# A two-layer trunk on one core: small products spread over more chunks, and the order of work at three seams moved

## The edit

The twelve denominator products of a layer go two to a chunk over six chunks, not three to a chunk over four. The four products that spread the row maxima go into chunks 0, 2, 4 and 6 instead of 2, 3, 4 and 5. The gate transposes go before chunk 6 instead of chunk 2, and the low part of the mixer's operand ahead of the fourth Q slab's work on VectorE. At the layer change three slabs instead of two are run half by half, with the order of ScalarE, VectorE and GpSimd changed to suit. In the one-hot loop one low part moves ahead of the wait for the decoded indices, and the first one-hots ahead of the next low part.

```diff
                 if layer < DEPTH - 1:
-                    for j in (1, 3):
+                    for j in (1, 2):                      # GpSimd: low parts at the layer change
...
                 of_x(0)
-                if not last:
-                    next_layers(2)
-                else:
+                if last:
                     y_out(1)
                 of_x(1)
                 if not last:
                     y_out(1)
+                    next_layers(2)
                     next_layers(3)
...
+                operand_lo(layer, USE_MIX)
                 z_group(layer, Z_Q, (3,))
-                operand_lo(layer, USE_MIX)
...
+                lo_part(layer, U_AT + HOT_AT, 0, 0)
                 dve.wait_ge(ret_mm, layer + 1)
...
                 dve.wait_ge(x_parked, layer * 16 + 16)
-                for j in range(2):
-                    lo_part(layer, U_AT + HOT_AT, 0, j)
...
-                with dve.Fori(0, GROUPS // RING) as g:
+                def turn(g, j, more=True):
+                    add_u(g * RING, j - 2)
+                    lo_part(layer, U_AT + HOT_AT + (j + 2) // RING * RING, g, (j + 2) % RING)
+                    if more:
+                        hot_rows(g * RING + (j + 1))
+
+                hot_rows(0)
+                lo_part(layer, U_AT + HOT_AT, 0, 1)
+                with dve.Fori(0, GROUPS // RING - 1) as g:
                     for j in range(RING):
-                        hot_rows(g * RING + j)
-                        add_u(g * RING, j - 2)
-                        lo_part(layer, U_AT + HOT_AT + (j + 2) // RING * RING, g, (j + 2) % RING)
+                        turn(g, j)
+                for j in range(RING):
+                    turn(GROUPS // RING - 1, j, j < RING - 1)
...
-                x_scaled(0)
-                x_scaled(1)
+                for k in range(2 if last else 4):
+                    x_scaled(k)
                 y_out(1)
-                x_scaled(2)
-                x_scaled(3)
+                for k in range(2 if last else 4, 4):
+                    x_scaled(k)
                 dve.wait_ge(y_mm, layer * 2 + 2)
-                for m in (2, 3):
-                    y_to_x(m)
-                    if last:
-                        dve.wait_ge(x_ffn, layer * X_PARTS + m + 1)
-                    x_scaled(2 * m)
-                    x_scaled(2 * m + 1)
+                y_to_x(2)
+                y_to_x(3)
+                if last:
+                    dve.wait_ge(x_ffn, layer * X_PARTS + 4)
+                for k in range(4, KB):
+                    x_scaled(k)
                 if not last:
-                    lo_part(layer, SLABS, 0, 2)
+                    lo_part(layer, SLABS, 0, 3)
...
                     for half in range(2):
-                        for j in range(2):
+                        for j in range(3):
...
-                wide_group(layer, Z_Q, Z_Q, pre_2, (2,))    # now within the branch of layer 0
...
                 def gates_by_token(k):
-                    if k != 2:
+                    if k != 6:
                         return
...
                 def maxima_to_all(k):
-                    if k < 2 or k >= 2 + LH:
+                    if k % 2:
                         return
-                    h = k - 2
+                    h = k // 2
...
                 def denominators(k):
-                    if k < LH:
-                        h = k
-                        nc.tensor.matmul(ps[:, 6, h:h + 1], s_w[:, h, 0:P], ones[:, 0:1], start=True, stop=True)
-                        nc.tensor.matmul(ps[:, 6, LH + h:LH + h + 1], s_w[:, h, P:T], ones[:, 0:1], start=True, stop=False)
-                        nc.tensor.matmul(ps[:, 6, LH + h:LH + h + 1], s_w[:, h, T:384], ones[:, 0:1],
-                                         start=False, stop=True)
-                    elif k < LH + TB:
-                        b = k - LH
+                    if k < 3 * LH // 2:
+                        for i in (2 * k, 2 * k + 1):
+                            h, part = i // 3, i % 3
+                            at = h if part == 0 else LH + h
+                            nc.tensor.matmul(ps[:, 6, at:at + 1], s_w[:, h, part * P:(part + 1) * P], ones[:, 0:1],
+                                             start=(part < 2), stop=(part != 1))
+                    elif k < 3 * LH // 2 + TB:
+                        b = k - 3 * LH // 2
```

More of the change, by code:

```diff
@@ L1380, in _ @@
                     wide_group(layer, Z_Q, Z_Q, pre_2, (0, 1), pre_chunk)
+                    wide_group(layer, Z_Q, Z_Q, pre_2, (2,))
                 else:
                     for half in range(2):
-                        for j in range(2):
+                        for j in range(3):
                             if half == 0:
```

## What the kernel has to compute

```python
def reference(x, mem, ...):
    for l in range(DEPTH):                                   # DEPTH = 2, SEQ = 256, D_MODEL = 1024
        h = rms_norm(x, g_mix[l])
        x = x + hybrid_mixer(h, w_in[l], ...)                # gated conv || chunkwise mLSTM, 4 heads
        h = rms_norm(x, g_xattn[l])
        x = x + memory_cross_attention(h, rms_norm(mem, g_mem[l]), ...)
        h = rms_norm(x, g_ffn[l])
        x = x + peer_ffn(h, w_pq[l], sub_keys[l], u_experts[l], v_experts[l])
    return rms_norm(x, g_final)

# mLSTM, per chunk of 128 tokens
    m_t = jnp.maximum(inter, jnp.max(D, axis=-1))            # row maxima
    s = jnp.einsum('bhtd,bhsd->bhts', q_, k_) * Dw
    num = jnp.einsum('bhts,bhsv->bhtv', s, v_) + ...
    den = jnp.sum(s, axis=-1) + ...                          # denominators
# PEER: 16384 experts, top 16 for each of 8 heads by product keys
    a = jax.nn.gelu(jnp.einsum('thkd,td->thk', ue, xb), approximate=False)
    return jnp.einsum('thk,thkd->td', g * a, ve)
```

## The kernel as it stood

| | |
|---|---|
| time, median of 3 (lowest, highest) | 2132.78 us (2130.16, 2136.34) |
| the profiled execution's own time | 2134.49 us |
| its span | 2132.4 us |
| TensorE busy (matmuls) | 2106.7 us, 99% |
| VectorE, ScalarE, GpSimd busy | 1639.7, 1142.0, 341.1 us |
| mean granted TensorE clock | 0.994 |
| granted clock, 96 to 108 us, in three windows of 4 us | 0.76, 0.50, 0.88 |
| granted clock, 1068 to 1076 us, in two | 0.86, 0.71 |
| granted clock, 1116 to 1124 us, in two | 0.84, 0.74 |
| granted clock, 1156 to 1164 us, in two | 0.53, 0.62 |

### One profiled run, no edit

One profiled execution on the slowest core, in us unless ns is written; L12 is line 12 of the kernel. 1 busy time (PEld: TensorE's weight loads), 2 busy tenths in 40 slices (PEclk: granted clock), 3 DMA queues, 4 the chain that ended last, 5 costly groups with the idle time before them and its releaser, 6 DMA issues. The chain is left out here.

```text
span 2132.4 us, 43548 instructions
## 1 busy us (share of the span) xinstructions
PE 2106.7 (99%) x13336; PEld 1858.1 (87%) x13336; DVE 1639.7 (77%) x2901; ACT 1142.0 (54%) x1763; POOL 341.1 (16%) x342
## 2 busy tenths in 40 slices
PE   8999999999999999999999999999999999999998
PEld 6898999998888888888878989999988888888886
DVE  7776769989888667777687857699898886666676
ACT  6544544456666554554565445444566665455453
POOL 4010110000000243333330101000000003333332
PEclk9999999999999999999999999999999999999999
DMA  6445557665555877777653454676655558777773
GB/s 226 130 159 168 168 194 231 226 206 187 184 187 187 272 240 242 241 240 243 209 178 119 164 180 164 199 230 225 202 190 184 184 188 282 244 238 242 241 240 129
DMA packets 174222, 435.19 MB, mean 204 GB/s; under 512 B 19504, under 2 KB 85040, under 8 KB 173136
## 3 DMA queue, kind: packets, MB, share of 16 engines
q1 hardware_dynamic: 173520, 430.06, 61.6%
q0 software_dynamic: 640, 4.32, 0.6%
HBM read 397.60 MB, written 36.70 MB: 204 GB/s over the span
## 5 line engine op out<-in xcount | busy, mean ns | idle before, releaser
L822 DVE TENSOR_TENSOR w_lo<-raw,w_hi 128x1024 fp32r<-128x1024 f32 x674 | 835.3, 1240 | 295.5 <-ACT w_hi L766 194.8
L1299 PE MATMUL ps<-act,w_hi 128*128 128x512 f32 x1632 | 598.7, 407 | 0.0
L1659 PE MATMUL ps<-w_hi,act 128*128 128x512 f32 x1936 | 597.1, 389 | 0.9 <-DVE act L1217 0.9
L1300 PE MATMUL ps<-act,w_lo 128*128 128x256 f32 x1632 | 457.0, 280 | 0.0
L1290 PE MATMUL ps<-act,w_hi 128*128 128x256 f32 x2432 | 439.8, 283 | 0.1
L766 ACT ACTIVATE w_hi<-raw 128x1024 fp32r<-128x1024 f32 x248 | 263.1, 1061 | 323.2 <-PE ps L1659 313.4
L1659 PEld LDWEIGHTS ps<-w_hi,act 128*128 128x128 f32 x1936 | 363.5, 188 | 77.3 <-DVE act L1217 1.7
L1290 PEld LDWEIGHTS ps<-act,w_hi 128*128 128x128 f32 x2432 | 380.0, 192 | 0.5 <-DVE act L892 0.4
L1659 PE MATMUL ps<-w_lo,act 128*128 128x512 f32 x968 | 376.6, 389 | 0.0
L1299 PEld LDWEIGHTS ps<-act,w_hi 128*128 128x128 f32 x1632 | 309.4, 190 | 68.0 <-issue 2.7
L1290 PE MATMUL ps<-act,w_lo 128*128 128x256 f32 x1216 | 344.1, 283 | 0.0
(11 more groups left out here) (269 smaller groups left out, 2277.0 us busy)
## 6 DMA issues: line engine op xcount, KB each, us to landing
raw<-slabs SPq DMA_DIRECT2D x680, 512.0 KB, 3.9
h_park<-h_out SPq DMA_DIRECT2D x256, 128.0 KB, 1.7
h_in<-h_park SPq DMA_DIRECT2D x250, 128.0 KB, 3.9
memT<-mem POOLq DMA_DIRECT2D x2, 1024.0 KB, 6.0
skT<-sub_keys POOLq DMA_DIRECT2D x2, 1024.0 KB, 7.9
x_park<-xT SPq DMA_DIRECT2D x2, 1024.0 KB, 5.6
xT<-x_park SPq DMA_DIRECT2D x2, 1024.0 KB, 7.3
xT<-x SPq DMA_DIRECT2D x4, 256.0 KB, 5.4
```

Source lines behind the costliest of these rows:

```text
L822: nc.vector.tensor_tensor(w_lo[:, j].rearrange("p k c -> p (k c)"), raw[:, j, :], w_hi[:, j].rearrange("p k c -> p (k c)").bitcast(FP32), ...
L1299: nc.tensor.matmul(ps[:, j, :], w_hi[:, j, k, :], a[:, :, k, :], start=(k == 0), stop=False)
L1300: last = nc.tensor.matmul(ps[:, j, 0:T], w_lo[:, j, k, :], a[:, 0, k, :], start=False, stop=(k == KB - 1))
L1659: last = nc.tensor.matmul(ps[:, 2 * b + half, :], a[:, j, b * P:(b + 1) * P], w[:, j, 4 * half:4 * half + 4, :].rearrange("p k c -> p (k c)"),
```

## Timing with the edit

Faster: a run takes 0.58% less time than it did.

The changed kernel takes 2120.97 us (median of 5; 2119.07 to 2124.66) where the kernel before took 2132.78 us: a ratio of 0.9942, 95% interval 0.9929 to 0.9955, or about 12 us less. Run again on another chip it took 2122.06 us beside 2136.73 us, a ratio of 0.9932 (0.991 to 0.9954).

The account below looks back on a forecast made before the run. TensorE's lowered clock was taken as the largest term, beside short waits. With the clock kept, 2.2 + 2 + 2 + 6.8 + 1.2 - 0.4, about 14 us, go: 2119 us, range 2114 to 2129.

Parts of the forecast that it names:

- main reason: On TensorE, the largest term is the clock, granted at 0.5 (1.2 GHz) behind denominators and layer 1's row maxima: 5.6 us expected.
- The denominators, put at 6.8 us: Behind the denominators of both layers, half clock loses 3.4 us in layer 1 and as much in layer 0: 6.8 us.
- Two narrow products a chunk keep the clock and three do not: In the denominator chunks, two narrow products a chunk instead of three keep TensorE's full clock: chance 0.65, worth 6.8 us.
- The fear that six chunks in a row are too long: Behind the denominators, six chunks in a row, longer than the head squares' four, might still lower the clock: 2126 us.
- 0.4 us for more chunks broken up: In the denominator stretches, four more chunks are broken up, a cost of 0.4 us taken off the gain.
- The wait for the first one-hots, 2.2 us: Before the first one-hots of the two layers, the 2.6 us wait should nearly vanish: 2.2 us gained.
- The feared loss: In the one-hot loop, VectorE's turn loses its slack: 0.1 us in each of 128 turns, giving about 2139 us.
- The gate waits, 2 us: Waits of 1.6 us before the gate weights and 0.7 us before the gate transposes should go: 2 us.
- The layer change, 2 us: At the layer change, 2.2 us waits and 1.7 us half clock could go, but GpSimd's sums hold TensorE: 2 us.
- The row maxima, 1.2 us: Behind layer 1's row maxima, 1.7 us lost to half clock, chance 0.7 of keeping it; 1.2 us in the sum.

## Afterwards

### Why the prediction was right, and where its sizes were off

The prediction was 2119 us, 2114 to 2129; the kernel took 2120.97 us. Its main reason holds: the greater part of the gain is time that TensorE no longer spends at 1.2 GHz, the lower of its two clock levels. In the profiled pair of executions, 13.2 us apart, TensorE's busy time fell by 9.4 us with the same number of matmuls, and its idle time by 3.8 us. The stretches behind the denominators (the twelve products of one moving column in each layer) and behind the row maxima of layer 1, where nothing waits in either trace, gave 7.4 us of it.

Over several executions the picture is the same, with scatter. On the second chip the mean granted clock went from 0.9955 (11 executions of the kernel before) to 0.999 (every one of six of the changed kernel); 0.0035 x 2136 us is 7.5 us of the 14.7 us between the medians there. One minus the granted clock overstates the loss somewhat, as the denominators below show. The one execution of the kernel before that had 0.999 took 2125.78 us, 3.7 us above the changed kernel's median there: about that much is left for the waits that went. With only the denominators spread in the kernel before, the clock rose from 0.9948 to 0.9969 and the time fell by 4.5 us; with both kinds of small products put back in the changed kernel it took 2126.46 us, some 7.5 us below the kernel before beside it, of which about 3.4 us are a higher mean clock and some 4 us waits.

That the sum came within 2 us owes something to errors that offset each other: in the profiled pair the denominators gave 0.9 us less than put and the gate waits about 0.5 us less; the layer change, the row maxima and the first one-hots gave 0.3 to 0.4 us each more, and the 0.4 us taken off did not come.

- **The denominators, put at 6.8 us.** The step that was mis-sized. Each of the two stretches lost 2.9 us in the profiled execution, not the 3.4 us got from one minus the granted clock: 5.9 us in all. And the falls of one execution were taken as those of every execution, which they are not: the denominators alone gained 4.5 us in the kernel before, and put back in the changed kernel they left 2123.89 us, a ratio of 0.9945 to the kernel before beside it, where the changed kernel had 0.9942 and, run again, 0.9932: 0.6 to 2.8 us. A fall also differs in length: with the denominators put back, the one in layer 0 cost 1.5 us, and layer 1 had none.
- **Two narrow products a chunk keep the clock and three do not.** This was the prediction's reason, at 0.65. The outcome was right, the reason too narrow. Of the changed kernel's eleven executions ten had a mean clock of 0.999 and one 0.998. Three in a row, in every second chunk, kept it as well: 0.999 in four of four executions, 2120.82 us. And three a chunk in four chunks running, or all twelve in a block, lowered it in some executions only. In these runs the spread over the stretch counts, and what it changes is the chance of a fall. The fear that six chunks in a row are too long was unfounded: the clock stays at 1.00 behind them in both layers.
- **0.4 us for more chunks broken up.** There is no such cost. From the first denominator to the head squares the stretch takes 9.0 us at full clock with three a chunk (9.02 us) and with two (9.01 us).
- **The wait for the first one-hots, 2.2 us.** Right: the wait of 2.6 us in the two layers is gone, and the two starts gained 1.4 and 1.1 us. The feared loss, that VectorE's turn in the one-hot loop has no slack any more, did not come: TensorE waits for no one-hot in the changed kernel, and the loop's pitch is 3.54 us in both.
- **The gate waits, 2 us.** Right: of 2.3 us before the gate weights and the gate transposes, 0.4 us are left. TensorE came to the gate weights 1.1 us earlier in layer 0 and gained 0.4 us there in layer 1.
- **The layer change, 2 us.** Right in its mechanism: three slabs run half by half hide the waits for the new operand, and TensorE then waits for the mean square, whose sums GpSimd ends too late. That wait was put at about 2.5 us and measured 1.4 us; from the first product of layer 1 to its gate weights 2.8 us were gained, 0.4 us of them from the gate wait. The prediction also counted 1.7 us of half clock there, and that too was one draw: with only the denominators changed in the kernel before, the same 2.2 us of waits left the clock at 1.00.
- **The row maxima, 1.2 us.** The sum took 1.7 us of lost clock times its chance of 0.7, though it was meant for the case in which the clock is kept. The profiled pair shows 1.5 us in layer 1. That trace had no fall in layer 0. With only the denominators changed, and with both kinds of small products put back, the clock fell there too (0.50 and 0.55 in the lowest window); in the first of these the stretch took 13.8 us where 10.7 us is its length at full clock. The prediction priced one layer only.

What stays open: how much the denominators' spacing alone is worth once the maxima are spread and the waits are gone (3.1 us by the medians of 4 executions each against the form with three in every second chunk, and those intervals overlap), and why a given execution falls in one layer and not in the other, and by how much.

### What to carry to other kernels

Where TensorE is recorded as busy and yet a stretch is too long, look at the granted clock by windows of a few us: here it fell to half for some us behind narrow products that lie close together, while the same products spread among wide ones cost nothing (9.0 us either way at full clock) and kept it at 0.999 on the mean in 14 of 15 executions of the changed kernel and of the form with three in every second chunk. A fall seen in one trace is one draw, so take the mean clock of several executions before putting a price on it. When waits at a seam are hidden, follow the next engine's chain: the gain ends where its result is first needed, as here at GpSimd's sums of squares.

### What was not expected of the hardware

- The clock falls while TensorE is recorded busy without a gap: 4.00 of 4.00 us in each window behind the small products, at a granted 0.50 to 0.62 in the lowest. At the layer change the changed kernel's TensorE stood still for 1.4 us and the clock stayed at 1.00.
- The same program falls in one execution and not in the next: the kernel before had mean clocks from 0.993 to 0.999 over 30 executions, and the one at 0.999 took 2125.78 us where the median beside it was 2136.73 us. The Trainium skill, "TensorE: Matmul & The Clock Gate", Part 1, says that the window in which the monitor that sets the clock looks at TensorE runs freely and is not reset when a kernel starts, so that the number of slow matmuls at a kernel's start differs from run to run. That would fit these executions, but the page speaks of the start and these falls lie in the middle, and no run here shows the monitor itself.
- A narrow denominator costs 0.22 us whether two or three stand together: a chunk with three is 1.02 us long, with two 0.80 us, and with none 0.35 us.
